# A one-layer hybrid decoder: the cross attention's memory keys move from the middle of the kernel to its start, the first middle layer norm and the next projection are reordered, and two products inside and before other stages are rearranged

## The chip, the cores and the metric

One core of a Trainium2 chip runs the whole kernel. The metric is device time in microseconds (us) of that core; lower is better. Times given as "us" are medians of several executions; the rows come from one profiled execution.

## What is computed

One decoder layer over 512 tokens of width 1024, all in float32, plus 256 memory tokens:

```
h = LN(x)
u, q, kv_c, kv_s, kv_w, g_nsa, g_mix = split(h @ w_in)
y_ssm = s5_branch(u)                       # state-space scan, GLU, @ ssm_w_out
y_nsa = nsa_branch(q, kv_*, g_nsa)         # compressed, selected, window attention
mixed = (sig(g_mix_a) * y_ssm + sig(g_mix_b) * y_nsa) @ w_out
h = LN1(ALPHA * h + mixed)
h = LN2(ALPHA * h + cross_attention(h, mem)) # k, v = mem @ w_kv ; 4 heads of 256
h = LN3(ALPHA * h + (silu(h @ w_gate) * (h @ w_up)) @ w_down)
```

ALPHA is 2 to the power 1/4. The memory keys, `mem @ w_kv[:, :1024]`, and the memory values, `mem @ w_kv[:, 1024:]`, depend on nothing that the layer computes.

## The kernel before

Each engine has its own hand-written program (`block.sync`, `.scalar`, `.gpsimd`, `.vector`, `.tensor`), and semaphores connect them. The order in the source is the order on the engine.

Dense products keep float32 accuracy by splitting both operands in a high part (`Hi`, fp32r) and a low rest (`Lo`): each product is three matmuls, hi by hi, hi by lo, lo by hi (`mm3`). A weight block is 128 by 1024 numbers (0.5 MB). It goes through four steps. SP loads it into `wraw[c % 4]` once block c-4 is used. ACT copies the high part into `whi` (`split(c)`). POOL writes `wlo = wraw - whi` (`lo(c)`) in place of `wraw`. PE uses it (24 matmuls of 128x512 for a tile of 512 tokens) and counts `w_used`. Until block `FOUR_FROM` there are two `whi` buffers, so `split(c)` has to wait until block c-2 is used; afterwards there are four. `STAGES` lists the blocks in order; all engines go through them in that order.

At the start, SP loads the tokens `x` and the first u blocks. DVE and ACT normalise the tokens (`token_stats`, `pair_variance`, `pair_low`, `token_high`), two token tiles at a time. PE turns them to feature-major (`turn_token`, L1454), DVE applies gain and bias into `hF` (L954), ACT and POOL make `hHi` and `hLo`, and the stage u follows. Between u's blocks stand `parameters()` and `turn_c()`, which start a long chain of small DVE operations that ends in `Pw` and is needed at L1538.

In the middle, after the attention loop, come the stages `nsa` (8 tiles) and `wx`: 16 blocks in which the 8 tiles of `w_out` alternate with 8 tiles of the memory keys (`memHi`, `memLo`, 256 columns). Before `wx`, PE transposes the memory tokens `memF` (L1759). Then comes `xv`, the memory values (8 blocks, 12 matmuls each), during which the first middle layer norm runs: PE's `variance(1)` (four float32 products with `mean_w`) after the first block of xv; ACT `delta_square`, `deviation`; DVE's reciprocal and `normalize`; ACT writes `hHi[m]` and `hF[m]` for each of 8 feature tiles m, with the splits of the xv blocks in between; DVE writes `hLo[m]` (`stream_lo`). Then `xq` begins, whose first tile needs `hHi`, `hLo`. The second middle layer norm, before the feed-forward stage `fin`, has the same form but no stage to run beside it.

Before `fout`, PE puts ALPHA times the residual into the output banks by 32 float32 products of `hF` with `alpha_w` (ALPHA on the diagonal).

In the attention loop (128 units), the step for an odd w waits for two copies `PTr` (by DVE and by ACT), then adds the compressed branch's product (`PTc`, `Vbd`) for every second pair, then the values' product (`PTr`, `VA`).

## Time and profile before

| | |
|---|---|
| median of 3 executions | 1145.24 us (1145.11 to 1145.89) |
| profiled execution | 1145.02 us |
| its span in the profile | 1143.2 us |
| PE busy in the span | 1106.3 us |
| DVE, POOL, ACT busy | 536.9, 500.7, 437.6 us |

A busy time of PE counts an instruction from its start to its modelled end, and starts overlap: a stream of 128x512 matmuls starts one every 0.23 us while each shows 0.39. So the length of a stretch is read from start to start, and the waits from the brackets of the timeline, `[idle before <-who released it]`.

### The profile page before, as it was taken

How to read it: one execution, taken by the hardware profiler on the slowest of the kernel's cores; microseconds unless marked ns; L12 is line 12 of the kernel's file. 1: busy time of each engine (PE TensorE's matmuls, PEld its weight loads, DVE VectorE, ACT ScalarE, POOL GpSimd, SP SyncE). 2: the span in 40 equal slices, each digit the busy share in tenths (PEclk: the TensorE clock that was granted, in tenths of full speed). 3: DMA queues.
4: the chain of work that ended last, by engine and by line, in shares of the span. 5: the costliest groups of instructions: out<-in, count | busy, mean ns of one | idle time of the engine just before them, and what ended most of it. 6: DMA issues, size and time to landing. Idle time of an engine off the chain costs nothing.

```text
span 1143.2 us, 16855 instructions
## 1 busy us (share of the span) xinstructions
PE 1106.3 (97%) x6109; PEld 891.1 (78%) x6109; DVE 536.9 (47%) x1121; ACT 437.6 (38%) x766; POOL 500.7 (44%) x320
## 2 busy tenths in 40 slices
PE   6999999999999999999999999979999999999996
PEld 5888888888876666678887786758888888888885
DVE  7999941321457667656346535482222232210006
ACT  4442234321456667733236433344222322222111
POOL 5642442441325455544656530446444444434442
PEclk9999999999999999999999999989999999999999
DMA  7742432772220000023444330314333333322232
GB/s 196 94 110 56 124 93 56 239 177 43 75 74 1 2 1 2 2 93 92 130 128 141 102 90 1 92 55 130 92 100 102 92 92 100 102 74 92 92 100 85
DMA packets 158384, 100.64 MB, mean 88 GB/s; under 512 B 18344, under 2 KB 146480, under 8 KB 158192
## 3 DMA queue, kind: packets, MB, share of 16 engines
q1 hardware_dynamic: 153408, 93.43, 29.1%
q10 hardware_dynamic: 4912, 6.35, 1.7%
q8 instruction: 41, 0.67, 0.2%
q14 instruction: 23, 0.19, 0.1%
HBM read 93.59 MB, written 2.10 MB: 84 GB/s over the span
## 4 chain that ended last, share of the span: by engine, by line
PE 81%; DVE 11%; issue 4%; POOL 2%; ACT 1%; DMA 0%; DVEq 0%; POOLq 0%; ACTq 0%
PE bank L1405 77%; PE bank L1729 3%; POOL wlo L830 2%; DVE Pw L899 1%; DVE xc L899 1%; DVE cm L899 1%; DVE Sr L1213 1%; DVE bank L1299 1%; DVE hLo L899 0%; DVE bnst L918 0%; DVE sp_th L970 0%; DVE Ptmp L899 0%; DVE xmax L1344 0%; PE bank L1538 0%; DMA xtok<-in_x 0%
## 5 line engine op out<-in xcount | busy, mean ns | idle before, releaser
L830 POOL TENSOR_TENSOR wlo<-wraw,whi 128x1024 fp32r<-128x1024 f32 x160 | 392.9, 2457 | 514.7 <-ACT whi L503 514.6
L503 ACT ACTIVATE whi<-wraw 128x1024 fp32r<-128x1024 f32 x160 | 169.4, 1060 | 544.3 <-PE bank L1405 198.8
L1405 PE MATMUL bank<-hHi,whi 128*128 128x512 f32 x736 | 290.4, 395 | 8.7 <-ACT hHi L543 6.8
L1405 PE MATMUL bank<-hHi,wlo 128*128 128x512 f32 x736 | 288.0, 391 | 0.0
L1405 PE MATMUL bank<-hLo,whi 128*128 128x512 f32 x736 | 282.7, 389 | 0.0
L1405 PEld LDWEIGHTS bank<-hHi,whi 128*128 128x128 f32 x736 | 139.1, 189 | 40.5 <-ACT hHi L543 7.6
L1405 PEld LDWEIGHTS bank<-hHi,wlo 128*128 128x128 f32 x736 | 139.1, 189 | 29.4
L1405 PEld LDWEIGHTS bank<-hLo,whi 128*128 128x128 f32 x736 | 138.2, 188 | 27.9
L870 POOL TENSOR_SCALAR Sr<-Sr,winv,gates 128x512 f32<-128x512 f32 (+3 forms) x128 | 76.5, 607 | 78.6 <-DVE winv L1224 78.5
L899 DVE TENSOR_TENSOR sLo<-sF,sHi 128x512 f32 x22 | 50.0, 2274 | 98.6 <-ACT sHi L771 98.6
L691 ACT ACTIVATE Sr<-Sr,nmax 128x512 f32<-128x512 f32 (+3 forms) x128 | 71.7, 560 | 43.9 <-DVE nmax L1213 42.1
L1213 DVE CUSTOM_DVE_ANT_0 Sr<-dist,bank 128x512 f32<-128x512 f32 (+3 forms) x128 | 61.3, 482 | 32.3 <-PE bank L1405 31.9
L1405 PE MATMUL bank<-whi,sHi 128*128 128x512 f32 x176 | 68.6, 389 | 0.0
L1405 PE MATMUL bank<-wlo,sHi 128*128 128x512 f32 x176 | 68.5, 389 | 0.0
L1405 PE MATMUL bank<-whi,sLo 128*128 128x512 f32 x176 | 68.5, 389 | 0.0
L1383 DVE BATCH_NORM_STATS2 st<-bank 128x6 f32<-128x512 f32 x8 | 5.4, 694 | 112.1 <-PE bank L1405 112.1
L1729 PEld LDWEIGHTS bank<-ident,Sr 128*128 128x128 f32 x320 | 33.8, 140 | 25.7 <-POOL Sr L870 12.4
L1405 PE MATMUL bank<-kqT 64*128 64x512 f32 (+3 forms) x128 | 51.1, 481 | 0.8 <-DVE nmax L1213 0.7
L1405 PE MATMUL bank<-kS,kqT 64*128 64x512 f32 (+3 forms) x128 | 50.9, 482 | 0.0
L899 DVE TENSOR_TENSOR sF<-sg,bank 128x512 f32<-128x512 f32 x22 | 15.1, 687 | 73.1 <-ACT sg L778 55.9
L1729 PE MATMUL bank<-ident,Sr 128*128 128x128 f32 x320 | 49.0, 284 | 0.0
L1405 PE MATMUL bank<-PTr,VA 128*64 128x128 f32 x640 | 47.6, 278 | 0.0
(316 smaller groups left out, 1699.1 us busy)
## 6 DMA issues: line engine op xcount, KB each, us to landing
wraw<-in_ffn_w_in SPq DMA_DIRECT2D x88, 256.0 KB, 3.1
wraw<-in_w_in SPq DMA_DIRECT2D x80, 256.0 KB, 3.3
wraw<-in_ffn_w_out SPq DMA_DIRECT2D x44, 256.0 KB, 2.7
wraw<-in_xattn_w_kv SPq DMA_DIRECT2D x32, 256.0 KB, 3.1
w<-in_cmp_w ACTq DMA_DIRECT2D x1, 4096.0 KB, 20.2
wraw<-in_nsa_w_out SPq DMA_DIRECT2D x16, 256.0 KB, 3.0
wraw<-in_w_out SPq DMA_DIRECT2D x16, 256.0 KB, 3.1
wraw<-in_xattn_w_q SPq DMA_DIRECT2D x16, 256.0 KB, 3.0
```

The lines of the kernel that those rows point to most:

```text
L503: act.activation(hi_of(c)[:, :], wraw[c % 4][:, :], ACT.Copy).then_inc(w_hi_ready, 1)
L691: act.activation(Sr[u % RING][:, 0:n], Sr[u % RING][:, 0:n], ACT.Exp, bias=nmax[:, u % 8:u % 8 + 1], scale=-1.0, accum_out=sums[:, qi % 2, ...
L830: pool.tensor_tensor(wlo[c % 4][:, :], wraw[c % 4][:, :], hi_of(c)[:, :].bitcast(F32), ALU.subtract).then_inc(w_lo_ready, 1)
L870: pool.tensor_scalar(Sr[u % RING][:, 0:n], Sr[u % RING][:, 0:n], winv[:, u // 2 % 4, e:e + 1], gates[:, qi, 3 * h + 1 + br:3 * h + 2 + br] ...
L899: return dve.tensor_tensor(o, a, b, op)
L1213: dve.tensor_tensor_reduce(Sr[u % RING][:, 0:n], dist[:, T - n:T], bank[SCORE_BANKS[u % 3]][:, 0:n], -SLOPES[h], 3e38, ALU.add, ALU.min, n ...
L1299: link(dve.reciprocal(bank[7][:, :], rstd[:, :]))
L1383: last = dve.bn_stats(st3[:, a, half, :], bank[2 * a + half][:, :])
L1405: return pe.matmul(o, w, a, start=start, stop=stop)
L1729: last = pe.transpose(bank[TURN_BANKS[v % 3]][:, P * kt:P * kt + P], Sr[v % RING][:, P * kt:P * kt + P], ident[:, :])
```

## The change

- The memory keys become the first dense stage, `kx`: memory tokens and blocks kx0 and kx1 are loaded first, then the tokens, then kx2 and kx3. PE transposes the memory tokens, does tiles 0 to 3, then 24 token transposes, tiles 4 to 7, `parameters()`, and the last 8 token transposes. The memory's high and low parts and the keys are stored to DRAM (1 MB each) and read back after the attention loop. The stage `wx` becomes `wo`, the 8 tiles of `w_out` alone.
- The first middle layer norm: `variance(1)` stands after the second block of xv instead of the first. ACT writes all eight `hHi`, two per split, and then all eight `hF`. DVE writes `hLo` after the whole normalisation. xq's first two tiles are done together: first all matmuls with `hHi`, then those with `hLo`.
- The alpha products: DVE multiplies `hF` by ALPHA in place (8 operations), and PE does transposes with `ident` in place of products with `alpha_w`.
- In the attention loop the compressed product stands ahead of the two waits for `PTr`.

The core of the diff (the removed parts of `wx`, and moves that follow from these, are left out):

```diff
-STAGES = [("u", 4), ("kvc", 4), ("q", 8), ("k", 4), ("gmixa", 6), ("glu", 2), ("gmixb", 2), ("sso", 4), ("v", 4),
-          ("gmixc", 8), ("nsa", 8), ("wx", 16),
+STAGES = [("kx", 8), ("u", 4), ("kvc", 4), ("q", 8), ("k", 4), ("gmixa", 6), ("glu", 2), ("gmixb", 2), ("sso", 4),
+          ("v", 4), ("gmixc", 8), ("nsa", 8), ("wo", 8),
...
+            column_tiles("kx", wX["xattn_w_kv"], 0, tiles=(0, 1))
+            for a in range(4):
+                sp_.dma_start(xtok[:, a, :], I["x"][0, a * P:(a + 1) * P, :]).then_inc(x_landed[a], 16)
+            column_tiles("kx", wX["xattn_w_kv"], 0, tiles=(2, 3))
...
+            column_tiles("kx", wX["xattn_w_kv"], 0, tiles=(4, 5))
...
+            column_tiles("kx", wX["xattn_w_kv"], 0, tiles=(6, 7))
+            sp_.wait_ge(memhi_ready, 4)
+            sp_.dma_start(kept["hi"], memHi0[:, :, :].bitcast(F32)).then_inc(mem_stored, 16)
+            sp_.wait_ge(memlo_ready, 4)
+            sp_.dma_start(kept["lo"], memLo0[:, :, :].bitcast(F32)).then_inc(mem_stored, 16)
+            for b in range(4):
+                u_block(b)
+            column_tiles("kvc", w_in, C_KVC, tiles=(0,))
+            sp_.wait_ge(kx_ready, KT)
...
+            act.dma_start(memF[:, :, :], I["mem"][0].rearrange("(a p) n -> p a n", p=P)).then_inc(mem_landed, 16)
...
+            split(0)
+            for j in range(4):
+                act.wait_ge(mem_turned, j + 1)
+                act.activation(memHi0[:, 2 * j:2 * j + 2, :], bank[2 + j][:, :].rearrange("p (k n) -> p k n", k=2),
+                               ACT.Copy).then_inc(memhi_ready, 1)
+            split(1)
             for pair in range(2):
                 two = slice(2 * pair, 2 * pair + 2)
                 act.wait_ge(var0_ready, pair + 1)
                 act.activation(rinv[:, two], rinv[:, two], ACT.Sqrt).then_inc(sd0_ready, 1)
                 token_high(2 * pair)
                 token_high(2 * pair + 1)
-                split(pair)
...
+            split(4)
+            split(5)
+            for k in range(3):
+                h0_hi(k)
+            split(6)
+            for k in range(3, 6):
+                h0_hi(k)
+            split(7)
+            act.wait_ge(par_landed, 48)
+            act.activation(araw[2][:, :, :], ldt[:, :, None].to_broadcast([NGP, 2, NS]), ACT.Exp).then_inc(dt_ready, 1)
+            split(8)
+            h0_hi(6)
+            h0_hi(7)
+            split(9)
...
+            act.dma_start(memHi[:, :, :].bitcast(F32), kept["hi"]).then_inc(mem_back, 16)
+            act.dma_start(memLo[:, :, :].bitcast(F32), kept["lo"]).then_inc(mem_back, 16)
+            act.dma_start(kxT[:, :, :], kept["key"]).then_inc(kx_back, 16)
...
+                split(b0 + t)
+                if t == 6:
+                    for m in range(4):
+                        square(1, m)
...
             b0 = BLOCKS["xv"]
+            split(b0 + 2)
             split(b0 + 3)
             delta_square(1)
             deviation(1)
             split(b0 + 4)
             for m in range(KT):
                 h_hi(act, 1, m, 16)
-                if m < 4:
-                    split(b0 + 5 + m)
-                elif m == 5:
+                if m % 2:
+                    split(b0 + 5 + m // 2)
+            for m in range(KT):
+                h_f(act, 1, m, 16)
+                if m == 3:
                     split(b0 + 9)
             split(b0 + 10)
             split_ahead("xq")
...
+            for c in range(9):
+                lo(c)
...
+            for j in range(4):
+                dve.wait_ge(memhi_ready, j + 1)
+                tt(memLo0[:, 2 * j:2 * j + 2, :], bank[2 + j][:, :].rearrange("p (k n) -> p k n", k=2),
+                   memHi0[:, 2 * j:2 * j + 2, :].bitcast(F32), ALU.subtract).then_inc(memlo_ready, 1)
...
             last = token_stats(2)
             pair_low(0)
+            mem_key(0)
             link(token_stats(3))
             pair_variance(1)
+            mem_key(1)
             pair_low(1)
...
+            for t in range(2, 4):
+                mem_key(t)
+            for k in range(3):
+                token_feature(k)
+            mem_key(4)
+            for k in range(3, 6):
+                token_feature(k)
+            for t in range(5, 8):
+                mem_key(t)
+            for k in range(6, 8):
+                token_feature(k)
...
+            normalize(1, lambda m: None)
+            for m in range(KT):
                 stream_lo(m)
...
+            for m in range(KT):
+                dve.wait_ge(hlo_ready, 2 * KT + m + 1)
+                dve.tensor_scalar(hF[:, m, :], hF[:, m, :], ALPHA, None, ALU.mult).then_inc(alpha_ready, 1)
...
+            def mem_key(t):
+
+                if t >= 2:
+                    pe.wait_ge(kx_ready, t - 1)
+                dense_tile(BLOCKS["kx"] + t, 6 + t % 2, memHi0, memLo0, n=MEM)
...
+            pe.wait_ge(w_hi_ready, 1)
+            for k in range(KT):
+                pe.wait_ge(memhi_ready, k // 2 + 1)
+                mm(bank[6][:, 0:MEM], whi[0][:, P * k:P * k + P], memHi0[:, k, :], k == 0, False)
+            pe.wait_ge(memlo_ready, 4)
+            for k in range(KT):
+                mm(bank[6][:, 0:MEM], whi[0][:, P * k:P * k + P], memLo0[:, k, :], False, False)
+            pe.wait_ge(w_lo_ready, 1)
+            for k in range(KT):
+                last = mm(bank[6][:, 0:MEM], wlo[0][:, P * k:P * k + P], memHi0[:, k, :], False, k == KT - 1)
+            last.then_inc(w_used, 1)
+            for t in range(1, 4):
+                mem_key(t)
+            pe.wait_ge(vec_ready, 1)
...
+                for k in range(6):
...
+            for t in range(4, 8):
+                mem_key(t)
...
+            parameters()
+            for k in range(6, 8):
+                pe.wait_ge(kx_ready, k + 1)
+                for a in range(4):
+                    last = turn_token(k, a)
+                last.then_inc(h0_turned, 1)
...
-                    pe.wait_ge(turned_dve, w // 2 + 1)
-                    pe.wait_ge(turned_act, w // 2 + 1)
...
+                    pe.wait_ge(turned_dve, w // 2 + 1)
+                    pe.wait_ge(turned_act, w // 2 + 1)
...
+            tile_stage("wo", mHi, mLo, tile_dve, TD["wo"], made=lambda k: (mlo_ready, k + 1), after={4: lambda: shift(1)})
+            pe.wait_ge(mem_back, 32)
...
-                if k == 0:
+                if k == 1:
                     variance(1)
-            tile_stage("xq", hHi, hLo, tile_dve, TD["xq"], made=lambda k: (hlo_ready, KT + k + 1))
+            b0 = BLOCKS["xq"]
+            pe.wait_ge(tile_dve, TD["xq"])
+            for k in range(KT):
+                w = slice(P * k, P * k + P)
+                pe.wait_ge(hhi_ready, KT + k + 1)
+                for s in range(2):
+                    pe.wait_ge(w_lo_ready, b0 + s + 1)
+                    mm(bank[s][:, :], hi_of(b0 + s)[:, w], hHi[:, k, :], k == 0, False)
+                    mm(bank[s][:, :], wlo[(b0 + s) % 4][:, w], hHi[:, k, :], False, False)
+            for s in range(2):
+                for k in range(KT):
+                    pe.wait_ge(hlo_ready, KT + k + 1)
+                    last = mm(bank[s][:, :], hi_of(b0 + s)[:, P * k:P * k + P], hLo[:, k, :], False, k == KT - 1)
+                last.then_inc(w_used, 1)
+            for t in range(2, KT):
+                pe.wait_ge(tile_dve, TD["xq"] + t - 1)
+                dense_tile(b0 + t, t % 2, hHi, hLo)
...
+                        pe.matmul(bank[2 * a + half][:, P * m:P * m + P], hF[:, 4 * half + m, P * a:P * a + P],
+                                  ident[:, :], start=m == 0, stop=False, is_transpose=True)
```

ACT, from the `Sqrt` of the first middle layer norm on. `whi` rows are the splits; the first one is block xv4, then xv5 and so on. Before:

```order
L527 ACTIVATE rstd_185<-rstd_185 128x512
L503 ACTIVATE whi2_59<-wraw2_51 128x1024
L543 ACTIVATE hHi_62<-xc_184,vecT_68 128x512
L545 ACTIVATE hF_61<-xc_184,vecT_68 128x512
L503 ACTIVATE whi3_60<-wraw3_52 128x1024
L543 ACTIVATE hHi_62<-xc_184,vecT_68 128x512
L545 ACTIVATE hF_61<-xc_184,vecT_68 128x512
L503 ACTIVATE whi0_57<-wraw0_49 128x1024
```

The same place of ACT's program now:

```order
L541 ACTIVATE rstd_184<-rstd_184 128x512
L517 ACTIVATE whi2_59<-wraw2_51 128x1024
L557 ACTIVATE hHi_62<-xc_183,vecT_67 128x512 x2
L517 ACTIVATE whi3_60<-wraw3_52 128x1024
L557 ACTIVATE hHi_62<-xc_183,vecT_67 128x512 x2
L517 ACTIVATE whi0_57<-wraw0_49 128x1024
L557 ACTIVATE hHi_62<-xc_183,vecT_67 128x512 x2
L517 ACTIVATE whi1_58<-wraw1_50 128x1024
L557 ACTIVATE hHi_62<-xc_183,vecT_67 128x512 x2
L517 ACTIVATE whi2_59<-wraw2_51 128x1024
L562 ACTIVATE hF_61<-xc_183,vecT_67 128x512 x4
L517 ACTIVATE whi3_60<-wraw3_52 128x1024
```

The split of xv5 stood behind one `hHi` and one `hF`; now it stands behind two `hHi`. The splits of xq0 (the last `whi2`) and xq1 (the last `whi3`) stand behind all eight `hHi`, the latter behind four `hF` too.

ACT at the start of the program, after its DMA issues. Before, the token normalisation came ahead of every split:

```order
L558 ACT_TABLE_LOAD
L558 ACTIVATE rinv_86<-rinv_86 128x2
L552 ACTIVATE xtok_88<-xtok_88,shift0_87,rinv_86 128x512 x2
L503 ACTIVATE whi0_57<-wraw0_49 128x1024
L558 ACTIVATE rinv_86<-rinv_86 128x2
L552 ACTIVATE xtok_88<-xtok_88,shift0_87,rinv_86 128x512 x2
L503 ACTIVATE whi1_58<-wraw1_50 128x1024
```

Now, with kx0 in `wraw0` and kx3 in `wraw3`:

```order
L517 ACTIVATE whi0_57<-wraw0_49 128x1024
L575 ACTIVATE memHi0_195<-bank2 128x512
L575 ACTIVATE memHi0_195<-bank3 128x512
L575 ACTIVATE memHi0_195<-bank4 128x512
L575 ACTIVATE memHi0_195<-bank5 128x512
L517 ACTIVATE whi1_58<-wraw1_50 128x1024
L581 ACT_TABLE_LOAD
L581 ACTIVATE rinv_85<-rinv_85 128x2
L569 ACTIVATE xtok_87<-xtok_87,shift0_86,rinv_85 128x512 x2
L517 ACTIVATE whi0_57<-wraw2_51 128x1024
L581 ACTIVATE rinv_85<-rinv_85 128x2
L569 ACTIVATE xtok_87<-xtok_87,shift0_86,rinv_85 128x512 x2
```

The next row is the split of kx3: it stands behind the normalisation of all four token tiles.

## Rows read from the trace of the kernel before

**Rows 1.** The page, part 1: busy us (share) and instructions.
```profile
PE 1106.3 (97%) x6109; PEld 891.1 (78%) x6109; DVE 536.9 (47%) x1121; ACT 437.6 (38%) x766; POOL 500.7 (44%) x320
```

**Rows 2.** PE's timeline, start: start, us, work, [idle before <-releaser].
```profile
9.54 3.22 PE L1454 MATMUL bank<-ident,xtok 128*128 128x128 f32 x14 [9.54 <-DVE xtok L935]
14.47 2.19 PE L1454 MATMUL bank<-ident,xtok 128*128 128x128 f32 x18 [1.25 <-DVE xtok L935]
17.25 0.60 PE L1405 MATMUL bank<-whi,hHi 128*128 128x512 f32 x1 [0.59 <-DVE hF L954]
42.89 0.47 PE L1405 MATMUL bank<-hHi,whi 128*128 128x512 f32 x1 [0.80 <-POOL wlo L830]
78.74 1.53 PE L1538 MATMUL bank<-ident,Pw 128*128 128x128 f32 x12 [0.54 <-DVE nmax L1041]
```

**Rows 3.** DVE and POOL in the first 14 us, columns alike.
```profile
4.44 2.54 DVE L918 BATCH_NORM_STATS2 bnst<-xtok 128x6 f32<-128x512 f32 x4 [1.23 <-DMA xtok<-in_x]
12.04 1.92 DVE L932 SCALAR_TENSOR_TENSOR shift<-bnmv,rinv 128x2 f32<-128x2 f32 x1
11.59 2.34 POOL L830 TENSOR_TENSOR wlo<-wraw,whi 128x1024 fp32r<-128x1024 f32 x1 [9.30 <-ACT whi L503]
```

**Rows 4.** DMA issues, 485 to 500 us; two stretches of windows.
```profile
memF<-in_mem ACTq DMA_DIRECT2D x1, 1024.0 KB, 4.8
5.00:10.00 5.00, 0.46 (x3) 0.49 (x4) 4.90 (x14) 2.51 (x4) 0.00 (x0) 1.00 1.04 384
490.00:535.00 45.00, 45.00 (x209) 37.00 (x209) 24.69 (x23) 13.69 (x17) 21.41 (x8) 1.00 0.34 105
```

**Rows 5.** PE, 534 to 606 us: memory transposes, key tiles.
```profile
534.75 1.91 PE L1759 MATMUL bank<-ident,memF 128*128 128x128 f32 x16
542.78 0.36 PE L1405 MATMUL bank<-memHi,whi 128*128 128x256 f32 x1 [0.66 <-POOL wlo L830]
551.43 0.28 PE L1405 MATMUL bank<-memHi,whi 128*128 128x256 f32 x1
554.30 0.40 PE L1405 MATMUL bank<-mHi,whi 128*128 128x512 f32 x1
605.88 0.50 PE L1405 MATMUL bank<-whi,memHi 128*128 128x512 f32 x1 [0.52 <-DVE kxT L1317]
```

**Rows 6.** Timeline of ACT, at the end of stage nsa.
```profile
536.64 0.63 ACT L725 ACTIVATE mHi<-mF 128x512 fp32r<-128x512 f32 x1 [4.82 <-DVE mF L899]
```

**Rows 7.** PE, DVE, ACT, 608 to 636 us: first middle layer norm.
```profile
608.73 1.02 PE L1405 MATMUL bank<-ssum,mean_w 128*128 128x512 f32 x2
611.76 0.79 PE L1405 MATMUL bank<-whi,memHi 128*128 128x512 f32 x1
623.26 0.50 PE L1405 MATMUL bank<-whi,memHi 128*128 128x512 f32 x1
635.60 0.50 PE L1405 MATMUL bank<-hHi,whi 128*128 128x512 f32 x1 [0.81 <-DVE hLo L899]
617.52 3.08 DVE L899 TENSOR_TENSOR xc<-xc,bank 128x512 f32<-128x512 f32 x5
618.24 0.82 ACT L543 ACTIVATE hHi<-xc,vecT 128x512 fp32r<-128x512 f32 x1 [3.20 <-DVE xc L899]
619.67 1.04 ACT L503 ACTIVATE whi<-wraw 128x1024 fp32r<-128x1024 f32 x1
```

**Rows 8.** PE and a window, second middle layer norm.
```profile
765.25 0.80 PE L1405 MATMUL bank<-hHi,whi 128*128 128x512 f32 x1 [6.78 <-ACT hHi L543]
758.00:780.00 22.00, 15.22 (x55) 11.97 (x54) 14.66 (x19) 14.52 (x20) 12.70 (x9) 0.77 0.17 51
```

**Rows 9.** PE's alpha products; the chain's row of Pw's transposes.
```profile
1007.37 7.30 PE L1405 MATMUL bank<-alpha_w,hF 128*128 128x128 f32 x64
78.74 3.85 PE bank L1538 x32
```

**Rows 10.** Timeline of PE, 380 to 383 us, inside the attention loop.
```profile
381.96 0.44 PE L1405 MATMUL bank<-PTc,Vbd 128*64 128x128 f32 x4 [0.30 <-ACT PTr L699]
```

177 lines of the change are left out of this document (71 added, 106 removed).

## Prediction, written before the changed kernel was run

> **What bounds the kernel.** I read the page's busy times first: PE is busy 1106.3 of the 1143.2 us span [rows 1], no other engine half as much. So the time is PE's work plus PE's waits, and PE's timeline gives the waits in its brackets. The reader is to see that they are few and lie in known places: 9.54 us before the first token transpose, 1.25 and 0.59 us before stage u starts at 17.25, 0.80 us before kvc, 0.54 us before Pw's transposes [rows 2]; 0.66 and 0.52 us around the key tiles [rows 5]; about a microsecond in xq's first tile [rows 7]; 6.78 us at the second middle layer norm [rows 8], which the change leaves; some 0.3 us at eight places of the attention loop [rows 10]. A change pays if it fills these, and costs if its order makes PE wait where it did not. The rest is bookkeeping of who must be ready when.
>
> **What the middle loses.** 16 transposes of the memory (1.91 us with the drain, 1.8 start to start) and 8 key tiles of 2.87 us (551.43 to 554.30), 23.0 us, and the two waits, 1.18 us [rows 5]: together **-26.0 us**.
>
> **What the start gains.** This decides, so I lay the new order out. The rate with long pieces is 384 GB/s, that of 512-byte pieces (a column tile) 105 over a share of 0.34, some 300 GB/s [rows 4]. Ahead of the tokens now stand the memory and kx0, kx1, 1 MB each: 2.7 + 3.5 = 6.2 us. Before, the first token tile had landed at 4.44 [rows 3]; now at 10.6, the others 1.3 us apart to 14.7, kx2 at 16.4, kx3 at 18.2. The memory alone takes 4.8 us from issue to landing [rows 4]; sharing, I take 6.0, and kx0 7.3.
> PE's first 14 transposes took 3.22 us, 0.22 each, the next 18 2.19, 0.12 each [rows 2]: the first ran at the lower of the clock's levels (1.2 GHz against 2.4). So the memory's 16 take 6.2 to 9.8. ACT splits kx0 and copies four banks to 10.5, splits kx1 to 11.6; DVE's low parts end at 11.3. A split takes 1.04 us, POOL's `lo` 2.34 [rows 3, 7], with handovers 3.6 from the split's start to PE, as 619.67 to 623.26 shows [rows 7]. kx0 is done at 13.7, kx1 at 17.3.
> DVE can start the token statistics only at 11.3: 2.54 us for two tiles [rows 3], then 0.5, the vector copies, the third tile's statistics at 16.1, the low halves to 17.4; ACT's two `token_high` to 18.0, split of kx2 to 19.1, kx2 ready at 21.7. The fourth tile's statistics end at 19.1. Here a small DVE operation meets POOL: at 12.04 one of 128x2 took 1.92 us, ending with POOL's `lo` (11.59 to 13.93) [rows 3]. lo(kx2) runs 19.2 to 21.6, and the second variance and its shift fall in it: 0 to 2.4 us, I take 1.2. The split of kx3, which stands behind both, then runs 22.8 to 23.9, and kx3 starts on PE at 26.5, ends 29.4. 24 token transposes, 2.8: 32.2. kx4 and kx5 are ready: 38.0. With two `whi` buffers split(c) waits for block c-2, so tile c starts 3.8 us after the end of c-2, where PE has only 2.9 of work: about 1.0 us of wait before kx6 and 0.6 before kx7, then 45.4. `parameters()` 0.5, the copy of kx7's key and eight transposes 1.0: **u starts at 46.9**, 29.65 later than at 17.25. With the middle: **+3.65 us**. Bounds: if no DVE operation meets POOL and every landing is a microsecond early, 43.5 (+0.2); if all meet it and the clock is low for two tiles, 49.5 (+6.2).
> The Trainium skill (GPSIMD Engine Reference, Specifications) says that POOL shares its SBUF interfaces with VectorE and contends with instructions in a two-port mode or with two SBUF inputs. By that rule, the trace agrees (1.92 us for a tiny operation), and it speaks against putting eleven more POOL operations beside the token normalisation; by it alone the block would be the full 2.4 and the term +4.85.
> The DVE chain to Pw starts at about 48.4 and took from 23.9 to 78.2 before; it now ends at 103, and PE comes to L1538 at 106: the 0.54 goes, and so does the 0.80 at kvc, whose split no longer stands behind a late Sin: **-1.3 us**. Margin 3 us; if it is gone, these come back. The stores (2 MB) leave while kx6 and kx7 run and u's first block has 3 us to spare; the read back, 3 MB, is done in 8 us at the start of stage nsa, whose blocks are loaded ahead: nothing.
>
> **wo's second tile.** The 1.8 us of transposes between nsa and wo were cover. ACT's last `mHi` ends at 537.27 [rows 6]; the split of wo1 behind it brings it to PE at 537.3 + 3.7 = 541.0, where PE is through wo0 at 534.75 + 5.5 = 540.2: **+0.8 us** (0 to 1).
>
> **The first middle layer norm.** Let V be the start of `variance(1)`, 608.73 before. hHi[0] starts at V + 9.5, and the split of xv5 stood at V + 10.9; PE took xv5 at V + 14.5, about when it was through with xv4 (three float32 steps, 3.0, and four blocks of 2.8) [rows 7]. Now V comes one block later for PE, so PE is through with xv4 at V + 3.0 + 3 x 2.8 = V + 11.4. And the split stands behind hHi[1], which waits for DVE's second multiplication (operations of 0.61 from 617.52) [rows 7]: V + 11.6, ready V + 15.2. **PE waits 3.7 us.** Then splits, every second hHi at 0.72, keep pace (xv6, xv7, xq0), and xv7 ends at V + 23.4. The split of xq1 stands behind four hF: V + 22.8, ready V + 26.4, while PE does two matmuls of xq0 and then needs xq1: **another 2.4 us**. Against that the waits for hHi and hLo in xq's first tile (0.81 and smaller ones with their restarts, 2.2 in all) go. Net **+3.9 us** (+2.5 if `lo` is quick and PE gains on xv2 to xv4; +6.5 if the clock falls once).
>
> **The alpha products.** 32 float32 products, recorded as 64 passes, take 7.30 us; 32 transposes of Pw take 3.85 [rows 9]. **-3.4 us** (-3.9 to 0, if accumulating transposes cost like products). DVE's eight scalings lie in 14 us of idleness there.
>
> **The compressed product first.** It takes 0.24 us start to start, and eight waits of 0.29 to 0.43 us like the one shown stand right before it [rows 10]: at most 8 x 0.24 = 1.9. **-1.6 us** (0 to -2.4).
>
> **Sum**: +3.65 - 1.3 + 0.8 + 3.9 - 3.4 - 1.6 = +2.0 us on the profiled execution's 1145.02 (span 1143.2); the median lies 0.2 above it, 1145.24. I say **1147.0**. A measurement of this kernel can tell 0.2%, 2.3 us, from no change: 1142.95 to 1147.5.
>
> **The rivals.**
> (a) The start packs well: u by 43.5 or earlier, since the landings are early and DVE slips between POOL's operations. For it: before, the second low halves were only 1.9 us late. Against: kx3's split stands behind four chains in row. 1147.0 - 3.4 = 1143.6, with a shorter wait in xv 1141 to 1143.5. Chance 0.18.
> (b) No wait at xv5, because ACT's order matters less than I read: 1147.0 - 3.7 = 1143.3. Against it, 619.67 to 623.26 shows PE taking xv5 right when its low part is there. Chance 0.10.
> (c) The slower side: the clock. A pause of 6.78 us was followed by matmuls at half the rate, the granted clock was 0.77 over 758 to 780 [rows 8], that is 22 x 0.23 = 5 us of full clock given away in that window, of which half fell on work. Pauses of 1.25 us at 14.47 did nothing [rows 2]. The new pauses (some 4 us before kx2, 3.7 at xv5, 2.4 at xq1) lie between. If a pause from some 2.4 us on lowers the clock, xq1's costs 2.6 us outright and the other two part of it: 1149.6 to 1152. Chance 0.17.
> (d) Transposes lower the clock: in the alpha stretch 32 of them follow each other. After them matmuls at half rate would cost some 2.6 us: 1149.6. Against: the clock rose while PE had done only transposes, between 9.54 and 14.47 [rows 2], and matmuls after Pw's 32 ran on at full rate. Chance 0.05. The Trainium skill (TensorE: Matmul & The Clock Gate, Part 4) says that transposes do not count as PE-busy in the same way; this trace speaks against it.
> The forecast keeps 0.50.
>
> **How the numbers follow.** The forecast's own range is 1144.2 to 1149.4, of its 0.50 about 0.32 within the 0.2% and 0.18 above. (a) gives 0.14 faster, 0.04 same; (b) 0.06 and 0.04; (c) and (d) 0.22 slower. So faster 0.20, same 0.40, slower 0.40. The range 1141.0 to 1151.5 takes in (a) down to its lower end and nearly all of (c); it leaves out some 2 in 10, for sizes that I misread by more than the bounds.
>
> **What would show it.** After: u's first matmul at 46.9, PE waits of about 4 and 2 us before kx2 and kx3 put down to POOL `wlo`; no wait at kvc and Pw; 3.7 us before xv5 and 2.4 us in xq0, both from POOL; the alpha transposes in under 4 us; the compressed waits under 0.1. The prediction is wrong if u starts before 44 or if xv shows no wait, and then the kernel is faster; or if the granted clock dips in new places.

## The result and the profile after

The changed kernel takes 1152.92 us, median of 20 executions (1150.32 to 1155.94); the kernel before 1146.05 us over its 20 (17 of them 1144.64 to 1146.64, three 1154.34 to 1154.62; no profile caught one of the three, so their cause is open). The ratio is 1.0057, with a 95% interval of 1.0045 to 1.0070: about 6.5 us slower, where 1147.0 was forecast and 1151.5 was the end of the range. The profiled execution is the shortest of the 20, 1150.32 us with a span of 1148.5, so it shows 5.3 us of the loss; where the rest sits is a question for the experiments.

The page of the changed kernel, part 1, busy times (before: [rows 1]):

```profile
PE 1107.7 (96%) x6077; PEld 892.4 (78%) x6077; DVE 539.6 (47%) x1128; ACT 439.4 (38%) x767; POOL 502.7 (44%) x320
```

PE's busy time hardly moved (1106.3 to 1107.7), although the alpha products alone gave back 3.65 us. So the loss is in PE's waits and in the rate of its matmuls. PE's timeline of the changed kernel, those rows that answer to [rows 2, 5, 7, 8, 9, 10]; `L1466` is the matmul helper:

```profile
6.74 3.65 PE L1528 MATMUL bank<-ident,memF 128*128 128x128 f32 x16 [6.74 <-DMA memF<-in_mem]
...
21.95 0.55 PE L1466 MATMUL bank<-memHi,whi 128*128 128x256 f32 x1 [3.30 <-POOL wlo L870]
...
40.17 0.35 PE L1466 MATMUL bank<-memHi,whi 128*128 128x256 f32 x1 [0.90 <-POOL wlo L870]
...
110.42 5.15 PE L1628 MATMUL bank<-ident,Pw 128*128 128x128 f32 x32 [3.67 <-DVE nmax L1105]
...
382.06 0.44 PE L1466 MATMUL bank<-PTc,Vbd 128*64 128x128 f32 x4
...
572.07 0.47 PE L1466 MATMUL bank<-mHi,whi 128*128 128x512 f32 x1 [0.48 <-POOL wlo L870]
...
631.59 0.50 PE L1466 MATMUL bank<-whi,memHi 128*128 128x512 f32 x1 [3.13 <-POOL wlo L870]
...
643.63 0.50 PE L1466 MATMUL bank<-hHi,whi 128*128 128x512 f32 x1 [1.50 <-POOL wlo L870]
...
774.70 0.79 PE L1466 MATMUL bank<-hHi,whi 128*128 128x512 f32 x1 [6.78 <-ACT hHi L557]
...
1016.22 3.65 PE L2006 MATMUL bank<-ident,hF 128*128 128x128 f32 x32
1019.63 0.47 PE L1466 MATMUL bank<-whi,sHi 128*128 128x512 f32 x1
```

Look at four places. The compressed product (382.06) has lost its bracket, and the alpha stretch is down to 3.41 us (1016.22 to 1019.63). At xv5 and in xq stand the two waits that were forecast (3.13 and 1.50). Before kx2 stands 3.30. And before Pw's transposes, where the forecast had no wait at all, stands 3.67, with 5.15 us for the 32 transposes that took 3.85 before.

Windows of the changed kernel, right behind three of these waits; the last three columns are PE's granted clock, the DMA share and GB/s:

```profile
20.00:25.00 5.00, 3.05 (x14) 3.08 (x15) 3.33 (x6) 2.67 (x4) 1.80 (x1) 0.63 1.11 230
110.00:115.00 5.00, 4.58 (x29) 4.58 (x30) 4.95 (x4) 2.91 (x6) 2.44 (x1) 0.66 0.00 1
630.00:635.00 5.00, 3.41 (x9) 2.71 (x10) 3.87 (x7) 5.00 (x7) 4.99 (x3) 0.72 0.33 99
```

Before, the granted clock of five-microsecond windows was under 1 only around the second middle layer norm and at the end [rows 8]. Now it is so behind each of the three large waits as well.

**The stretches.** Below are distances between starts in PE's timeline: from the span's start to u's first matmul; on to Pw's transposes; on to the next dense tile (the Pw stage); from Tc's transposes to wo (attention and nsa, before with the memory transposes); wo to xv; xv to the first product `xPT,vx` of the cross attention (xv, layer norm, xq). The other stretches agree to 0.2 us in all kernels, with one exception (0.7 us between the Pw stage and Tc in ln1_ahead) and two that differ: alpha (7.06 before, 3.41 after), and the one ahead of it, 240.8 to 242.4, which begins right behind the 6.78 us wait. The kernels below "after" are the experiments; each is described in the next section, and `_2` marks a second run of the same kernel.

| kernel | to u | to Pw | Pw stage | Tc to wo | wo | xv, xq | span |
|---|---|---|---|---|---|---|---|
| before | 17.25 | 61.49 | 9.37 | 227.03 | 69.46 | 79.79 | 1143.2 |
| after | 47.63 | 62.79 | 10.67 | 223.61 | 45.19 | 83.94 | 1148.5 |
| again | 47.42 | 64.90 | 12.20 | 223.63 | 45.18 | 84.89 | 1153.2 |
| again_2 | 47.46 | 64.90 | 11.32 | 223.60 | 45.18 | 83.83 | 1151.3 |
| kx_alone | 47.45 | 62.80 | 10.90 | 225.49 | 45.19 | 79.63 | 1149.7 |
| sin_early | 47.26 | 61.66 | 9.23 | 223.63 | 45.19 | 83.71 | 1145.7 |
| sin_early_2 | 48.86 | 61.66 | 9.23 | 223.63 | 45.19 | 83.79 | 1147.3 |
| mst_late | 47.46 | 58.96 | 10.08 | 223.61 | 45.18 | 84.66 | 1144.7 |
| start_split | 45.88 | 61.97 | 10.68 | 223.61 | 45.18 | 83.95 | 1145.9 |
| ln1_old | 49.07 | 62.52 | 10.60 | 223.64 | 45.18 | 80.53 | 1146.0 |
| ln1_old_2 | 47.73 | 64.90 | 11.27 | 223.58 | 45.20 | 79.76 | 1147.7 |
| var_k0 | 47.30 | 64.91 | 12.18 | 223.65 | 45.18 | 81.97 | 1149.8 |
| ln1_ahead | 48.66 | 64.90 | 12.14 | 223.62 | 45.19 | 79.05 | 1148.3 |
| sin_ln1 | 47.29 | 61.35 | 9.24 | 223.60 | 45.18 | 79.62 | 1141.3 |
| sin_ln1_2 | 47.83 | 61.36 | 10.90 | 223.58 | 45.20 | 79.66 | 1144.0 |
| all4 | 45.80 | 58.86 | 10.06 | 223.61 | 45.19 | 79.13 | 1136.5 |
| b_alpha_comp | 18.36 | 61.36 | 9.38 | 225.21 | 69.46 | 80.63 | 1139.1 |
| b_best | 18.24 | 61.44 | 9.37 | 225.20 | 69.45 | 79.25 | 1137.8 |

After less before, in order: +30.38, +1.30, +1.30, -3.42, -24.27, +4.15, then -0.60 up to alpha, -3.65, and +0.14 elsewhere: +5.33, the 5.3 us between the spans.

The start is not the same in every execution. Thirteen of these profiles have the changed kernel's start unedited. In ten u begins at 47.26 to 47.83, in three (sin_early_2, ln1_old, ln1_ahead) at 48.66 to 49.07. In those three PE's granted clock is 0.74 to 0.92 over 25 to 35 us, while kx3 runs.

**Why Pw is late.** The wait's bracket names DVE. (It names `nmax`, a memset beside the end of the chain; what PE needs is `Pw`.) Here are ACT, DVE and POOL of the changed kernel over the chain of small operations that leads to Pw (`L517` is a split, `L870` a low part, `L899` the zeroing of Mst). First ACT:

```profile
50.53 0.20 ACT L606 ACTIVATE sp_er<-sp_er 128x16 f32<-128x16 f32 x1
53.76 1.06 ACT L517 ACTIVATE whi<-wraw 128x1024 fp32r<-128x1024 f32 x1 [3.04 <-PE bank L1466]
60.44 1.06 ACT L517 ACTIVATE whi<-wraw 128x1024 fp32r<-128x1024 f32 x1 [5.62 <-PE bank L1466]
...
62.81 0.22 ACT L610 ACTIVATE sp_s<-sp_th 128x16 f32<-128x16 f32 x1
```

DVE:

```profile
50.73 2.42 DVE L1035 TENSOR_SCALAR sp_th<-sp_th 128x16 f32<-128x16 f32 x1
63.17 2.21 DVE L940 TENSOR_TENSOR sp_s<-sp_s 128x16 f32<-128x16 f32 x1 [10.03 <-ACT sp_s L611]
65.41 3.00 DVE L1040 TENSOR_SCALAR sp_s<-sp_s 128x16 f32<-128x16 f32 x1
68.45 2.33 DVE L940 TENSOR_TENSOR LP<-sp_er,sp_s 128x16 f32<-128x16 f32 x1
...
103.42 4.49 DVE L940 TENSOR_TENSOR Ptmp<-Bt,FP 128x2048 f32<-128x2048 f32 x1
107.94 2.29 DVE L940 TENSOR_TENSOR Pw<-Pw,Ptmp 128x2048 f32<-128x2048 f32 x1
```

POOL:

```profile
62.94 2.41 POOL L870 TENSOR_TENSOR wlo<-wraw,whi 128x1024 fp32r<-128x1024 f32 x1
65.29 3.10 POOL L899 MEMSET Mst<- 128x3584 f32 x1
68.34 2.41 POOL L870 TENSOR_TENSOR wlo<-wraw,whi 128x1024 fp32r<-128x1024 f32 x1
...
102.55 3.21 POOL L870 TENSOR_TENSOR wlo<-wraw,whi 128x1024 fp32r<-128x1024 f32 x1 [3.52 <-ACT whi L517]
107.98 4.46 POOL L870 TENSOR_TENSOR wlo<-wraw,whi 128x1024 fp32r<-128x1024 f32 x1 [2.23 <-ACT whi L517]
```

DVE had the angle ready at 53.15. ACT's Sin stands behind the split of u's fourth block (60.44), which has to wait for u's second block; so DVE sat idle for 10.03 us. Then three operations of 128x16, 0.17 us each by themselves, took 2.2 to 3.0 us: each ends just where a POOL operation ends (65.35, 68.39, 70.75). The chain ran from 48.9 to 110.2, 61.3 us, where it had taken 54.7 (23.9 to 78.55).

### The profile page after: what moved, and what is told of

Its sections match the earlier page's. It is cut to its first block, busy times and chain, and to the rows that moved or that the text cites. A ratio compares the mean times of both kernels' runs of the same rounds, so it can differ in the third digit from the quotient of the medians.

```text
span 1148.5 us, 16830 instructions
## 1 busy us (share of the span) xinstructions
PE 1107.7 (96%) x6077; PEld 892.4 (78%) x6077; DVE 539.6 (47%) x1128; ACT 439.4 (38%) x767; POOL 502.7 (44%) x320
## 4 chain that ended last, share of the span: by engine, by line
PE 77%; DVE 8%; issue 7%; POOL 5%; ACT 2%; DMA 1%; DVEq 0%; POOLq 0%; SPq 0%; ACTq 0%
PE bank L1466 72%; POOL wlo L870 4%; PE bank L1819 4%; DVE cm L940 1%; DVE Pw L940 1%; DVE Ptmp L940 1%; DMA wraw<-in_xattn_w_kv 1%; ACT whi L517 0%; PE bank L1628 0%; DVE Sr L1278 0%; DVE bnst L959 0%; DVE xmax L1403 0%; PE bank L1515 0%; DVE xPT L1417 0%; PE bank L2006 0%
## 5 line engine op out<-in xcount | busy, mean ns | idle before, releaser
L870 POOL TENSOR_TENSOR wlo<-wraw,whi 128x1024 fp32r<-128x1024 f32 x160 | 394.2, 2466 | 524.6 <-ACT whi L517 524.5
L517 ACT ACTIVATE whi<-wraw 128x1024 fp32r<-128x1024 f32 x160 | 169.2, 1059 | 525.0 <-PE bank L1466 213.2
L1466 PE MATMUL bank<-hHi,whi 128*128 128x512 f32 x736 | 289.6, 393 | 8.3 <-ACT hHi L557 6.8
L1466 PE MATMUL bank<-hHi,wlo 128*128 128x512 f32 x736 | 287.7, 391 | 0.0
L1466 PE MATMUL bank<-hLo,whi 128*128 128x512 f32 x736 | 280.2, 389 | 0.0
L1466 PEld LDWEIGHTS bank<-hHi,whi 128*128 128x128 f32 x736 | 139.0, 189 | 38.6 <-ACT hHi L557 7.6
L1466 PEld LDWEIGHTS bank<-hHi,wlo 128*128 128x128 f32 x736 | 138.9, 189 | 29.1
L1466 PEld LDWEIGHTS bank<-hLo,whi 128*128 128x128 f32 x736 | 138.2, 188 | 28.4
L1466 PE MATMUL bank<-whi,sHi 128*128 128x512 f32 x176 | 68.6, 390 | 0.0
L1466 PE MATMUL bank<-wlo,sHi 128*128 128x512 f32 x176 | 68.5, 389 | 0.0
L1466 PE MATMUL bank<-whi,sLo 128*128 128x512 f32 x176 | 68.5, 389 | 0.0
L1819 PEld LDWEIGHTS bank<-ident,Sr 128*128 128x128 f32 x320 | 33.9, 140 | 25.8 <-issue 12.9
L1466 PE MATMUL bank<-kqT 64*128 64x512 f32 (+3 forms) x128 | 51.1, 481 | 1.0 <-DVE nmax L1278 0.8
L1466 PE MATMUL bank<-kS,kqT 64*128 64x512 f32 (+3 forms) x128 | 50.9, 482 | 0.0
L1466 PE MATMUL bank<-PTr,VA 128*64 128x128 f32 x640 | 47.7, 278 | 0.3
```

The source lines that it names most:

```text
L517: act.activation(hi_of(c)[:, :], wraw[c % 4][:, :], ACT.Copy).then_inc(w_hi_ready, 1)
L870: pool.tensor_tensor(wlo[c % 4][:, :], wraw[c % 4][:, :], hi_of(c)[:, :].bitcast(F32), ALU.subtract).then_inc(w_lo_ready, 1)
L1466: return pe.matmul(o, w, a, start=start, stop=stop)
L1819: last = pe.transpose(bank[TURN_BANKS[v % 3]][:, P * kt:P * kt + P], Sr[v % RING][:, P * kt:P * kt + P], ident[:, :])
```

## The experiments

Ratios are to the kernel before on the same chip, with their 95% intervals. No kernel here leaves out any part of the computation.

**again: the changed kernel, nothing edited.**

> The changed kernel once more, nothing edited, to see what differs between executions: its median was 1152.9 us, but its 20 times went from 1150.3 to 1155.9, where those of before lie within 2 us, and the profiled one was the shortest (1150.32). Theory: the variable part is PE's clock after the new pauses (before kx2, before Pw's transposes, at xv5); then this profile, if it is of a longer execution, shows the same waits to within 0.3 us and the granted clock below 1 for longer behind one of them. Rival: a transfer at the start lands later in some executions, which shows as a longer wait before kx0, kx2 or kx3 with the clock as in the first profile. Median expected 1152 to 1154.

Measured: 1154.07 us (1150.93 to 1155.02), ratio 1.0070 (1.0056 to 1.0084), its profiled execution the longest of its five, span 1153.2. The theory's "same waits to within 0.3 us" failed: the wait before Pw is 5.91 us, not 3.67. The rival failed too: memory, kx2 and kx3 come in at the same times (6.93, 21.98, 27.57). Its PE, DVE and POOL at Pw:

```profile
103.13 4.49 DVE L940 TENSOR_TENSOR Ptmp<-Bt,FP 128x2048 f32<-128x2048 f32 x1
107.66 4.47 DVE L940 TENSOR_TENSOR Pw<-Pw,Ptmp 128x2048 f32<-128x2048 f32 x1
...
107.64 2.34 POOL L870 TENSOR_TENSOR wlo<-wraw,whi 128x1024 fp32r<-128x1024 f32 x1 [2.17 <-ACT whi L517]
...
112.32 6.68 PE L1628 MATMUL bank<-ident,Pw 128*128 128x128 f32 x32 [5.91 <-DVE nmax L1105]
```

Compare with the first profile. There DVE's last operation of the chain started at 107.94, 0.04 us ahead of POOL's low part: DVE took 2.29, POOL 4.46. Here POOL is first, by 0.02 us: POOL takes 2.34, DVE 4.47. Their times add up, nearly, and whoever starts first decides over 2.2 us of PE's time. The later profiles bear this out: in kx_alone DVE is first by 0.03 us and PE waits 3.68; in again_2, ln1_old_2, var_k0 and ln1_ahead POOL is first by 0.01 to 0.04 us and PE waits 5.90 or 5.91. Behind it the Pw stage took 12.20 us instead of 9.37, and 10.67 in the first profile: the clock was low for longer (the windows at 110 and 115 both have 0.66), as it was at xv5 (0.50 over 635 to 640). These two, the 2.24 us of the wait and the length of the slow stretches, make most of the 4.7 us between the two profiled spans. The spread of the 20 times, 1150.3 to 1155.9, also holds the start's 0.8 to 1.8 us; how the executions without a profile divide among these is not shown. And the expectation's "those of before lie within 2 us" holds for 17 of 20 only.

**sin_early: Sin ahead of the split of u's fourth block.**

```diff
             split(10)
-            split(11)
             act.wait_ge(angle_ready, 1)
             act.activation(sp["s"][:, :], sp["th"][:, :], ACT.Sin).then_inc(sin_ready, 1)
             act.activation(sp["s2"][:, :], sp["th"][:, :], ACT.Sin, scale=0.5).then_inc(sin_ready, 1)
+            split(11)
```

> The changed kernel with ACT's two Sin one place earlier, ahead of the split of u's fourth block instead of behind it. In the changed kernel DVE waited 10.03 us for Sin, because that split waits for u's second block (60.44), and DVE's chain to Pw ended 3.67 us too late for PE, at a clock that then fell (Pw's transposes 5.15 us instead of 3.85). Theory: the place behind the split is the cause. Then Sin runs at about 56.5 instead of 62.8, the chain ends 5 to 6 us earlier, PE's wait before Pw is 0 to 0.5 us, the transposes take 3.85 us, and the kernel is 4.5 to 5.5 us faster than the changed one (about 1148). Rival: the chain is late because its small operations meet POOL's (2.2 to 3.0 us each instead of 0.17); then it meets them elsewhere, the wait stays above 2 us, and the gain is under 2 us.

Measured: 1149.16 us (1147.52 to 1150.60), ratio 1.0036 (1.0022 to 1.0050). ACT, DVE and PE of sin_early:

```profile
55.77 0.22 ACT L609 ACTIVATE sp_s<-sp_th 128x16 f32<-128x16 f32 x1
...
56.12 0.39 DVE L940 TENSOR_TENSOR sp_s<-sp_s 128x16 f32<-128x16 f32 x1 [3.35 <-ACT sp_s L610]
...
65.25 2.79 DVE L1046 TENSOR_SCALAR sp_nr<-LP 128x16 f32<-128x16 f32 x1
65.33 2.71 DVE L1047 RECIPROCAL sp_den<-sp_den 128x16 f32<-128x16 f32 x1
...
108.92 3.71 PE L1628 MATMUL bank<-ident,Pw 128*128 128x128 f32 x32 [2.54 <-DVE nmax L1105]
```

Sin came 7 us earlier, the chain ended only 1.5 us earlier than in the first profile of the changed kernel and 3.4 earlier than in again. The theory had 5 to 6, a wait of 0 to 0.5 and a median of about 1148. Both causes are real: the place of Sin, and, as the rival had it, operations that now meet POOL elsewhere. The gain, 4.9 us under the run "again" on the same chip, lies in the 4.5 to 5.5 of the theory, but not by its mechanism: the wait shrank by 1.1 to 3.4 us only, and the Pw stage, with the clock up, by another 1.4 to 3.0. On another chip the same edit gave 1.65 us (sin_early_2).

**mst_late: sin_early, and POOL's zeroing of Mst behind the chain.**

```diff
-            pool.wait_ge(h0_turned, KT)
-            pool.memset(Mst[:, 0:CH - 1, :, :], 0.0).then_inc(m_zero, 1)
-            lo_range(12, BLOCKS["gmixc"] + 2)
+            lo_range(12, 20)
+            pool.wait_ge(h0_turned, KT)
+            pool.memset(Mst[:, 0:CH - 1, :, :], 0.0).then_inc(m_zero, 1)
+            lo_range(20, BLOCKS["gmixc"] + 2)
```

> sin_early with one POOL operation moved: the zeroing of Mst (3.09 us, which stood at 64.9 to 68.0, in the middle of DVE's chain of small operations) stands behind the low part of the tenth block from u's first on, where POOL sat idle for 14.7 us, and DVE's chain to Pw is over. It tells whether POOL's work as such stretches DVE's chain: in sin_early the two DVE operations beside this zeroing took 2.79 and 2.71 us instead of 0.17 and 0.25 and ended with it. Theory: without it these two end about 2.5 us sooner, Pw's last multiplication meets POOL no worse, and PE's wait before Pw falls from 2.5 us to under 0.8. Rival: those operations are slow for another reason (operands landing, their own form); then the wait stays at 2.3 us or more.

Measured: 1145.94 us (1145.17 to 1147.70), ratio 0.9994 (0.9977 to 1.0012), against 1.0036 and 1.0039 of sin_early. DVE and PE of mst_late:

```profile
65.44 0.17 DVE L1047 TENSOR_SCALAR sp_nr<-LP 128x16 f32<-128x16 f32 x1
65.53 0.25 DVE L1048 RECIPROCAL sp_den<-sp_den 128x16 f32<-128x16 f32 x1
...
108.86 2.12 PE L1629 MATMUL bank<-ident,Pw 128*128 128x128 f32 x16 [0.53 <-ACT Wst L653]
```

The same two operations, with no POOL operation beside them, take 0.17 and 0.25 us. DVE's chain no longer makes PE wait (the theory wanted under 0.8 us); PE begins Pw's transposes at 106.42, and what is left is 0.53 us behind ACT's copies inside the stage, which takes 10.08 with the clock up. One POOL operation of 3.1 us that nobody waited for had cost 1.85 us in the two stretches of the profiles (61.66 + 9.23 less 58.96 + 10.08). The ratios say 0.42%, 4.8 us, but they are from different chips, and what the rest of it is stays open.

**start_split: the splits of kx2 and kx3 one step earlier.**

```diff
             for pair in range(2):
                 two = slice(2 * pair, 2 * pair + 2)
+                if pair == 1:
+                    split(3)
                 act.wait_ge(var0_ready, pair + 1)
                 act.activation(rinv[:, two], rinv[:, two], ACT.Sqrt).then_inc(sd0_ready, 1)
+                if pair == 0:
+                    split(2)
                 token_high(2 * pair)
                 token_high(2 * pair + 1)
-                split(2 + pair)
```

> The changed kernel with two of ACT's splits at the start one step earlier: kx2's split ahead of the normalisation of the first two token tiles (behind their square root), kx3's split ahead of the square root of the second pair. In the changed kernel PE waited 1.65 to 3.30 us before kx2 and up to 2.5 us before kx3, in executions with the clock lowered behind it too. Theory: the place of the splits in ACT's order is the cause. Then the waits before kx2 and kx3 fall to under 1 us together, tokens come at most 1 us later, and u starts at 44 to 45 instead of 47.4: 2 to 3.5 us faster than the changed kernel (1150 to 1152). Rival: the loads of kx2 and kx3, which stand behind the tokens, land too late (after 16 and 18 us); then ACT waits for them in front of the tokens' normalisation, which moves back by as much, and u starts no earlier than 47.

Measured: 1148.06 us (1143.87 to 1151.45), ratio 1.0010 (0.9994 to 1.0026); u starts at 45.88. ACT's two splits, kx1's first matmul and PE's start of kx2:

```profile
18.58 1.06 ACT L517 ACTIVATE whi<-wraw 128x1024 fp32r<-128x1024 f32 x1 [3.56 <-PE bank L1469]
...
21.60 1.06 ACT L517 ACTIVATE whi<-wraw 128x1024 fp32r<-128x1024 f32 x1 [0.55 <-PE bank L1469]
...
18.27 0.41 PE L1469 MATMUL bank<-memHi,whi 128*128 128x256 f32 x1
...
22.26 0.36 PE L1469 MATMUL bank<-memHi,whi 128*128 128x256 f32 x1 [0.75 <-POOL wlo L873]
```

In the changed kernel kx2's split stood here, right behind the first pair's `token_high`:

```profile
16.92 1.52 ACT L569 ACTIVATE xtok<-xtok,shift,rinv 128x512 f32<-128x512 f32 x2 [1.69 <-DVE shift L973]
18.34 1.04 ACT L517 ACTIVATE whi<-wraw 128x1024 fp32r<-128x1024 f32 x1
```

Neither theory named what now holds kx2. ACT waited 3.56 us for PE, not for a landing: with two `whi` buffers kx2's split has to wait until kx0 is used. In this execution kx0's matmuls started one every 0.21 us (though the granted clock of 15 to 20 us reads 1.00), and kx0 was used at 18.3. In the changed kernel's profile they started every 0.12, kx0 was used at 15.6, and the split followed the tokens' operations without a wait. So two bounds lie close together, the tokens' operations and, when kx0 runs slowly, kx0 itself; kx2 starts at 22 in both profiles, and only kx3 gained. u came later than the 44 to 45 expected. The gain in the span of the profiles is 2.6 us, within the 2 to 3.5 expected; the ratios, from different chips, would give 5.4.

**ln1_old: the layer norm and xq in the old order.** The edit gives ACT's, DVE's and PE's parts of it back their old form; the core:

```diff
-                if m % 2:
-                    split(b0 + 5 + m // 2)
-            for m in range(KT):
                 h_f(act, 1, m, 16)
-                if m == 3:
+                if m < 4:
+                    split(b0 + 5 + m)
+                elif m == 5:
                     split(b0 + 9)
...
-                if k == 1:
+                if k == 0:
                     variance(1)
```

> The changed kernel with the first middle layer norm and xq's first tiles in the order of before: variance after xv's first block, hHi and hF of a tile together with a split after each of the first four, hLo two behind in DVE's normalisation, xq tile by tile. The stretch from xv's first to xq's end took 4.15 us longer in the changed kernel than before (3.13 us wait at xv5, 1.50 in xq, clock 0.72 over 630 to 635). Theory (that of the prediction): the new order costs this. Then both waits go, 0.8 us comes back in xq's first tile, and the kernel is 3.5 to 4.5 us faster than the changed one (about 1149). Rival: the waits come from the stage before (wo without the key tiles leaves ACT and DVE no slack), so that they stay with the old order too, and the gain is under 1.5 us.

Measured: 1145.72 us (1144.40 to 1150.19), ratio 1.0002 (0.9984 to 1.0020). The stretch xv, xq is down from 83.94 and 84.89 to 80.53, and to 79.76 in a second profile: 3.4 to 5.1 us, where the new order had cost 4.15 to 5.1. The 0.8 us between the two profiles belongs to the old order itself: xq's first tile waits 1.68 us in ln1_old and 1.71 in b_alpha_comp, 0.83 in ln1_old_2 and 0.81 in before. The median fell by more than the theory's 3.5 to 4.5 us, by 8.35 us under the run "again" on the same chip; on another chip it was 4.05 (below).

**var_k0: the new order, but variance behind the first block.**

```diff
-                if k == 1:
+                if k == 0:
                     variance(1)
```

> The changed kernel with variance back behind xv's first block, all else of the new order kept (eight hHi with a split after each second, then hF, xq's two tiles together). It splits the cost of the layer norm's part: by the prediction's arithmetic the later variance is 2.8 us of the 3.7 us wait at xv5, the splits' places the other 0.9. Theory: the wait at xv5 falls from 3.1 to about 0.3 to 1.0, the 1.4 us in xq (xq1's split behind hF) stay or grow to 2.4, and the kernel is 2.5 to 4 us faster than the changed one (1150 to 1151.5). Rival: the splits' places are the cause, then the wait at xv5 stays above 2 us and the gain is under 1 us.

Measured: 1149.62 us (1144.94 to 1152.94), ratio 1.0015 (0.9993 to 1.0037), too wide for a verdict on 2 us. The profile gives one: the stretch is 81.97, and PE's timeline has

```profile
632.26 0.50 PE L1466 MATMUL bank<-whi,memHi 128*128 128x512 f32 x1 [0.52 <-POOL wlo L870]
...
643.39 0.50 PE L1466 MATMUL bank<-hHi,whi 128*128 128x512 f32 x1 [2.23 <-POOL wlo L870]
```

So 2.6 of the 3.1 us at xv5 came from the later variance, and 2.23 us then appear in xq, near the 2.4 of the prediction. mst_late has both waits, 3.13 us at xv5 and 2.22 in xq, where the clock stayed up between them; where it fell behind xv5 PE came to xq later and waited 1.2 to 1.6 us there.

**ln1_ahead: the new order, the splits one place earlier.**

```diff
             split(b0 + 4)
+            split(b0 + 5)
             for m in range(KT):
                 h_hi(act, 1, m, 16)
                 if m % 2:
-                    split(b0 + 5 + m // 2)
+                    split(b0 + 6 + m // 2)
             for m in range(KT):
                 h_f(act, 1, m, 16)
-                if m == 3:
-                    split(b0 + 9)
```

> The changed kernel with the splits of xv5 to xq1 one place earlier on ACT: xv5's directly behind xv4's and ahead of the first hHi, the next after the second hHi and so on, xq1's ahead of all hF; variance, hLo and xq as in the changed kernel. Theory: PE's 3.1 us before xv5 come from the split's place behind hHi[1], which waits for DVE's second multiplication, and the 1.4 in xq from xq1's split behind four hF; so both waits fall to under 0.5 us, the clock stays up, and the kernel is 4.5 to 7 us faster than the changed one (1147 to 1149). Rival: what counts is that variance stands a block later and all layer norm work with it; then the wait moves into xq (hHi not ready) with 3 us or more, and the gain is under 2 us.

Measured: 1146.63 us (1145.79 to 1150.09), ratio 0.9998 (0.9978 to 1.0018). PE's timeline at xv5 and in xq:

```profile
636.95 0.50 PE L1465 MATMUL bank<-whi,memHi 128*128 128x512 f32 x1 [0.47 <-POOL wlo L869]
...
644.06 0.50 PE L1465 MATMUL bank<-hHi,whi 128*128 128x512 f32 x1 [0.91 <-POOL wlo L869]
```

The stretch is 79.05, 0.7 under the old order's 79.79. The second wait is over the 0.5 us that the theory allowed. So neither the later variance nor the new order has to cost: with the splits ahead of the `hHi` they are a small gain (b_best below, on the kernel before: 79.25 against 80.63).

**sin_ln1: sin_early and ln1_old together.**

> sin_early and ln1_old together: the changed kernel with ACT's Sin ahead of the split of u's fourth block, and with the first middle layer norm in the old order. Theory: the two losses are independent and add (1154.1 of the changed kernel on that chip, less 4.9, less 8.3): about 1141, some 4 us under the kernel before. Rival: ln1_old's 8 us were partly the same clock and chance as sin_early's, so that together they give no more than 9 of the 13: 1145 or above.

Measured: 1145.39 us (1143.08 to 1147.75), ratio 0.9997 (0.9986 to 1.0009). Seen beside the earlier figures, taken on another chip, the rival was right (the sum of the two gains would have given 1141); so the four were run again side by side on one chip.

> The changed kernel again, on one chip with the three that follow, since the earlier ones were taken on two. Median expected 1152 to 1154, with PE's wait before Pw at one of two values, 3.7 us (DVE's last multiplication clear of POOL) or 5.9 us (beside it).

> sin_early again on the same chip: 3.8 to 5 us under the changed kernel, if the earlier result holds (the profile then showed 2.5 us of wait before Pw in place of 3.7 to 5.9, and the clock up behind it).

> ln1_old again on the same chip: 7 us under the changed kernel (its median on the first chip was 1145.7 against 1154.1) if the layer norm's order is worth that much; 4.5 us (the 4.2 to 5 us between the two orders' stretches in the profiles) if the rest was chance in which value the wait before Pw took.

> Both again on the same chip. Theory: DVE's chain to Pw ends at moments that depend on which of its operations fall beside one of POOL's; moving Sin shifts all of them, so its gain varies between 1 and 5 us and the two do not add: 0 to 2 us under ln1_old. Rival: they add, and the earlier figure was a matter of the chip: 4 to 5 us under ln1_old.

Measured on that chip: changed kernel 1152.37 (ratio 1.0050, 1.0037 to 1.0063), sin_early 1150.72 (1.0039, 1.0026 to 1.0052), ln1_old 1148.32 (1.0013, 0.9996 to 1.0030), both 1145.47 (0.9995, 0.9980 to 1.0010). So sin_early gave 1.65 us, not the 3.8 to 5 expected, and ln1_old 4.05, not 7. Together they give 6.9 us; Sin gives 2.85 over ln1_old, which lies between what the two theories wanted. So they add within what such medians can tell, and the surplus over it stays open. What the profiles add: the wait before Pw is 5.9 us in again, again_2, ln1_old_2, var_k0 and ln1_ahead, 3.4 to 3.7 in the first profile, ln1_old and kx_alone, 2.96 in start_split, and 2.35 to 2.54 in the four with Sin early and the zeroing in its old place. Whether the clock then falls is not settled by the wait: windows of sin_early (wait 2.54) and of sin_ln1_2 (2.37) over the same microseconds, sin_early first:

```profile
110.00:115.00 5.00, 5.00 (x65) 4.96 (x64) 5.00 (x2) 3.64 (x8) 0.95 (x1) 1.00 0.02 3
```

```profile
110.00:115.00 5.00, 5.00 (x34) 5.00 (x32) 5.00 (x2) 4.14 (x8) 1.22 (x1) 0.66 0.00 1
```

**kx_alone: the memory keys first, everything else as before.** The changed kernel with ln1_old's edit, alpha by products and the compressed product behind the waits:

```diff
-                        pe.matmul(bank[2 * a + half][:, P * m:P * m + P], hF[:, 4 * half + m, P * a:P * a + P],
-                                  ident[:, :], start=m == 0, stop=False, is_transpose=True)
+                        mm(bank[2 * a + half][:, P * m:P * m + P], hF[:, 4 * half + m, P * a:P * a + P], alpha_w[:, :],
+                           m == 0, False)
```

> The changed kernel with everything undone but the memory keys as first stage (layer norm and xq in the old order, alpha by products with alpha_w, compressed product behind the waits). It prices the largest part by itself. By the stretches: u +30.4 to +31.8, to Pw and through its stage +1.9 to +6, wo without key tiles -24.3, memory transposes -1.8: a loss of 5 to 9 us against before, 1150 to 1154, ratio 1.0045 to 1.008. Rival: the loss belonged to the combination with the other parts, and the memory keys first alone is within 2 us of before.

Measured: 1153.66 us (1149.24 to 1159.87), ratio 1.0061 (1.0040 to 1.0082). The largest part of the change is a loss by itself, of 7 us, within the 5 to 9 expected; in its profile the span is 6.5 above before's.

**b_alpha_comp: the kernel before with the two small parts alone.**

```diff
-            dve.tensor_scalar(alpha_w[:, :], ident[:, :], ALPHA, None, ALU.mult).then_inc(alpha_ready, 1)
+            for m in range(KT):
+                dve.wait_ge(hlo_ready, 2 * KT + m + 1)
+                dve.tensor_scalar(hF[:, m, :], hF[:, m, :], ALPHA, None, ALU.mult).then_inc(alpha_ready, 1)
...
-                    pe.wait_ge(turned_dve, w // 2 + 1)
-                    pe.wait_ge(turned_act, w // 2 + 1)
...
+                    pe.wait_ge(turned_dve, w // 2 + 1)
+                    pe.wait_ge(turned_act, w // 2 + 1)
```

> The kernel before with two parts of the change alone: alpha by transposes, and the compressed product ahead of the waits for PTr. Theory: they stand alone and are worth what the changed kernel's trace shows, 3.65 us in the alpha stretch (7.06 to 3.41) and 1.6 us in the attention loop: about 1140.8, ratio 0.9954. Rival: the attention loop's 1.6 us come from elsewhere (kept in the changed kernel by another alignment of engines), so only the 3.65 stay: 1142.4.

Measured: 1140.44 us (1139.89 to 1140.97), ratio 0.9956 (0.9942 to 0.9969), as expected to 0.4 us.

**b_best and all4: versions that beat both kernels.** b_best is b_alpha_comp with the layer norm and xq of ln1_ahead. all4 is the changed kernel with the edits of sin_early, mst_late, start_split and ln1_ahead.

> The kernel before with three parts of the change and without the memory keys first: alpha by transposes, compressed product first, and the new order of the layer norm and of xq, with the splits of xv5 to xq1 one place earlier as in ln1_ahead. In ln1_ahead the stretch from xv to the attention's products took 79.05 us, in before 79.79, with alpha and compressed product alone 80.63. Theory: the new layer norm order with the splits ahead is worth 0.7 to 1.5 us, so 1139 to 1139.7, ratio 0.994 to 0.9948. Rival: with the key tiles still in the stage before, xv's first blocks come later on ACT and the order gives nothing or costs a wait at xv5: 1140.4 or more.

> The changed kernel with all repairs: Sin early, the splits of kx2 and kx3 early, the splits of xv5 to xq1 early, the zeroing of Mst late. By the stretches of the single runs (u at 45.9, then 59.5 to Pw, 9.2, 221.3, 223.6, 45.2, 79.1 from xv to the attention's products, and the rest as in the changed kernel) the span is 1137 us and the time about 1138.8, ratio 0.994: 14 us under the changed kernel and under the 1140.4 of the kernel before with alpha and compressed product alone. Rival: the repairs push one another's losses along (an earlier u only makes the chain to Pw late again by as much); then it is 1141 to 1143.

Measured, side by side: b_best 1139.71 us (1138.63 to 1139.90), ratio 0.9928 (0.9900 to 0.9957); all4 1138.23 us (1136.46 to 1138.92), ratio 0.9918 (0.9887 to 0.9950). Both came within 0.6 us of what was expected. PE's timeline of all4 at the places of the three lost waits:

```profile
107.09 2.12 PE L1631 MATMUL bank<-ident,Pw 128*128 128x128 f32 x16 [0.52 <-ACT Wst L656]
...
625.27 0.50 PE L1469 MATMUL bank<-whi,memHi 128*128 128x512 f32 x1 [0.47 <-POOL wlo L872]
...
632.42 0.50 PE L1469 MATMUL bank<-hHi,whi 128*128 128x512 f32 x1 [0.96 <-POOL wlo L872]
```

In all4 no wait between kx0's first matmul and the second middle layer norm is over 1.4 us, the granted clock is under 1 only around that layer norm and at the end, and the times lie within 2.5 us. Moving the memory keys to the start then does not cost any more; over b_best it gives 1.5 us of median. The intervals of the two ratios overlap widely, though seven of b_best's eight times lie above all six of all4's, so a small gain is likely and not settled.

## Why the prediction was wrong

**Middle, forecast -26.0 and wo's second tile +0.8.** kx_alone shows wo -24.27, the wait of 0.48 before wo1 in it, and the memory transposes -1.54: -25.8 against -25.2. Right.

**Start, forecast +29.65.** It was +30.38, and +30.2 in the next two profiles. The forecast of u at 46.9 was 0.4 to 0.9 early in ten profiles and 1.8 to 2.2 in the three where kx3 ran with the clock low, all within its bounds; kx2 (21.7) and kx3 (26.5) were within 1.1 in the first two profiles. kx2's split stood behind the tokens' operations, as read; that kx0's use would hold it almost as long was overlooked (start_split). Of the meetings of DVE with POOL I had put 1.2 us; the one that came, DVE's second `rinv` beside kx2's low part, took 2.15.

**kvc and Pw, forecast -1.3: the step that failed.** The forecast let DVE's chain to Pw end at 103, 3 us ahead of PE. It started at 48.9 (forecast 48.4) and PE was there at 106.75 (forecast 106), so both of these were right, and the 0.80 us at kvc went as forecast. But I carried the chain's length over as a constant, and it ended at 110.2. It holds a hand-over to ACT and a dozen meetings with POOL, and the change moves both: DVE's first half went through in 4.2 us (before 13.5, beside POOL), Sin, which had followed the angle at once, now stood behind a split, 10 us away, and the second half, 40.8 us before, took 47.1 because it met the zeroing of Mst and more low parts. The two stretches to Pw and through its stage became +2.6 instead of -1.3 in the shortest execution. That is a miss of 3.9 us; the span missed the sum by 3.3, since the other terms gave 0.6 back. In again and again_2 they are +6.2 and +5.4. sin_early shows the hand-over's part and mst_late the part of the meetings with POOL; with both mended (mst_late, all4) PE no longer waits for the chain. The row that warned was there: 128x2 in 1.92 us beside POOL [rows 3]; I used it for the start and not for the chain behind it. A smaller slip: on the median before, 1145.24, the sum of +2.0 gives 1147.2, not 1147.0.

**The layer norm, forecast +3.9.** +4.15 (83.94 less 79.79); with ln1_old it is +0.7 and 0.0, with ln1_ahead -0.7. Waits 3.13 and 1.50 for 3.7 and 2.4 (2.22 in xq where the clock stayed up); var_k0 gives the later variance 2.6 of it, where the arithmetic above it had 2.8. The mechanism was right. That the size came so close has some luck in it: the waits were smaller, and the low clock behind xv5, not in this term, made up for it.

**Alpha, forecast -3.4; compressed, -1.6.** -3.65, and -1.82 to -1.88 (225.21 in b_alpha_comp against 227.03 before; 223.61 after against 225.49 in kx_alone). Right, and confirmed on the kernel before by b_alpha_comp.

**The clock, rival (c).** It came true beside the forecast's mechanism, which I had priced as alternatives. The Pw stage runs at 9.23 us with the clock up and took 10.6 to 12.2 without: 1.4 to 3.0 us. Behind kx2 the low clock cost next to nothing: with it u began at 47.63, without it (again) at 47.42. The median lies 2.6 us above the profiled execution; the Pw stage's clock, the two values of the wait before Pw and the later start of u are each large enough to be in it, and their shares are not shown. I took the difference of median and profile (0.2) from three executions of before, which is too few: over 20 its median is 1146.05, 0.8 higher. That was the second miss, in the range. Rival (d), that transposes lower the clock, did not come true: the matmuls behind the 32 alpha transposes step at 0.23 to 0.31 us, and the window 1020 to 1030 has a clock of 1.00. Its evidence from the start was one execution: of the 32 token transposes before u, the last 18 took 2.19 us in before but 4.10 in b_alpha_comp, whose start is the same program, and u began 1.1 us later there.

## What to carry to other kernels

A chain on one engine that crosses others has no fixed length: when it is moved, lay each hand-over out anew, and each operation that another engine's can hold up, as for PE. An operation moved off one engine's critical path can still sit in another's: the zeroing that nobody waited for cost 1.85 us of PE's stretches, and a split ahead of Sin 1.65 us of median on one chip and 4.9 on another. And when a change gives PE new waits of 2 us or more, look at the spread of the times and at several profiles; one execution shows one draw.

## What was not expected of the hardware

**Many DVE operations take turns with POOL's, whole operations at a time.** DVE's 128x2048 product and POOL's low part of 128x1024 take 2.29 and 2.3 to 2.4 us alone. Where both start together one keeps its time and the other shows nearly the sum, 4.45 to 4.47; in seven profiles a lead of 0.01 to 0.04 us decided which. Small operations (0.17 us for 128x16) end with POOL's, up to 3.0 us later, with one input as with two (TENSOR_SCALAR, RECIPROCAL), and POOL's zeroing blocks like its subtraction. The Trainium skill (Trainium Architecture — The Big Picture, What this means for kernel authors) calls the port pair of these engines "an exclusive lock (not a bandwidth split)"; the rows agree. But not every DVE operation is held: four BATCH_NORM_STATS2 of 128x512 in the changed kernel took 2.46 us beside a low part (12.00 and 12.05), as against 2.54 alone [rows 3], and a DVE memset of 128x1024 took 0.91 us both beside a low part (before, 55.66) and alone (after, 88.10).

**A wait does not decide on the clock by its length.** 2.37 us was followed by a granted clock of 0.66 and 2.54 us by 1.00, at the same place of nearly the same program. Behind kx0's first matmul, the waits of 3.3 us and more were all followed by windows under 1. Those of 2.1 to 3.15 us were so in some profiles and not in others: 2.12 us at kx2 was in kx_alone (0.74), and of six waits of 2.47 to 2.49 at kx3 three were followed by a low clock (ln1_old, sin_early_2, ln1_ahead) and three not (again, sin_early, var_k0); 3.13 us at xv5 was in the changed kernel (0.72) and not in mst_late, whose window fell only 10 us later, behind 2.22 us in xq (0.77). What decides between them these runs do not show.
